# Reordering the weight splits and value copies of the seven-product feed-forward layers

## The edit

It moves Pool's last subtraction of each turn (w12 minus w11) ahead of the splits of pieces 2, 3 and 4, and the split of piece 1 ahead of the first subtraction, in both feed-forward layers. In the first block it also lets ACT copy the whole first half of the value product out of PSUM (512 columns in place of 2), has DVE read that copy in one instruction per tap in place of two, lets TensorE wait for that copy in place of the product of an earlier block, rounds pieces 2 and 3 of a following block after the Silu in place of before it, and lets DVE do the value taps ahead of the residual additions.

```diff
@@ -666,15 +666,17 @@
                 if k == 0:
                     pool.wait_ge(comb_split_ff, 2 * KB + 4)
                 pool.tensor_tensor(f_sum[:, :], w21, w22, ALU.add).then_inc(w_combined, 1)
+                pool.wait_ge(piece_rounded, 5 * k + 2)
+                lower(1, w12).then_inc(piece_split, 1)
                 pool.drain()
                 pool.tensor_tensor(w21, w11, w21, ALU.subtract).then_inc(w_combined, 1)
                 pool.drain()
                 pool.tensor_tensor(w11, f_sum[:, :], w11, ALU.subtract).then_inc(w_combined, 1)
-                for q, src in ((1, w12), (2, w11), (3, f_sum[:, :]), (4, w21)):
+                pool.drain()
+                pool.tensor_tensor(w12, w12, w11, ALU.subtract).then_inc(w_combined, 1)
+                for q, src in ((2, w11), (3, f_sum[:, :]), (4, w21)):
                     pool.wait_ge(piece_rounded, 5 * k + q + 1)
                     lower(q, src).then_inc(piece_split, 1)
-                pool.drain()
-                pool.tensor_tensor(w12, w12, w11, ALU.subtract).then_inc(w_combined, 1)
                 pool.drain()
                 for n, (q, src) in enumerate(((5, w12), (6, w22))):
                     pool.wait_ge(weights_rounded, t + n + 1)
@@ -720,15 +722,17 @@
                 if c == 0:
                     pool.wait_ge(parts["hidden2"][1], i * 8 - 4)
                 pool.tensor_tensor(w_sum, w21, w22, ALU.add).then_inc(w_combined, 1)
+                pool.wait_ge(piece_rounded, i * 10 + (5 * pair + 2))
+                lower(1, w12).then_inc(piece_split, 1)
                 pool.drain()
                 pool.tensor_tensor(w21, w11, w21, ALU.subtract).then_inc(w_combined, 1)
                 pool.drain()
                 pool.tensor_tensor(w11, w_sum, w11, ALU.subtract).then_inc(w_combined, 1)
-                for q, src in ((1, w12), (2, w11), (3, w_sum), (4, w21)):
+                pool.drain()
+                pool.tensor_tensor(w12, w12, w11, ALU.subtract).then_inc(w_combined, 1)
+                for q, src in ((2, w11), (3, w_sum), (4, w21)):
                     pool.wait_ge(piece_rounded, i * 10 + (5 * pair + q + 1))
                     lower(q, src).then_inc(piece_split, 1)
-                pool.drain()
-                pool.tensor_tensor(w12, w12, w11, ALU.subtract).then_inc(w_combined, 1)
                 pool.drain()
                 for n, (q, src) in enumerate(((5, w12), (6, w22))):
                     pool.wait_ge(weights_rounded, i * FF2_TILES + (t + n + 1))
@@ -1195,7 +1199,7 @@
                     else:
                         pe.wait_ge(weights_split, t + q - 4)
                     if q == 0 and k >= 2:
-                        pe.wait_ge(product_ready, f - 1)
+                        pe.wait_ge(part_copied, 4 * k - 4)
                     if q == 1 and k:
                         pe.wait_ge(quad_taken, 3 * k - 2)
                     if q == 2:
@@ -1851,7 +1855,7 @@
                 else:
                     act.wait_ge(tile_done, up_at(f) + 2)
                     act.activation(T[:, 3, cols(0)], own_bank(f), ACT.Copy, scale=tap(f, 1, 0))
-                    act.activation(T[:, 1, 510:512], own_bank(f)[:, 510:512], ACT.Copy).then_inc(part_copied, 1)
+                    act.activation(T[:, 1, cols(0)], own_bank(f), ACT.Copy).then_inc(part_copied, 1)
 
             plain_gated(0)
             plain_gated(1)
@@ -1865,8 +1869,10 @@
             last.then_inc(comb_rounded_ff, 1)
             for f in range(FF_PLAIN, FB):
                 if not follows_pair(f):
-                    for q in range(4):
-                        pair_round(f, q)
+                    pair_round(f, 0)
+                    pair_round(f, 1)
+                pair_round(f, 2)
+                pair_round(f, 3)
                 pair_copy(f, 0)
                 pair_round(f, 4)
                 pair_round(f, 5)
@@ -1886,9 +1892,6 @@
                     pair_round(f + 1, 1)
                 gate_tap(f, 1)
                 value_tap(f, 0)
-                if pair_follows(f):
-                    pair_round(f + 1, 2)
-                    pair_round(f + 1, 3)
                 act.wait_ge(taps_done, 2 * FF_PLAIN + f - FF_PLAIN + 1)
                 act.activation(T[:, 2, :], T[:, 2, :], ACT.Silu).then_inc(acted, 1)
                 if not pair_follows(f):
@@ -2605,8 +2608,8 @@
                     if behind is not None:
                         behind(n)
 
-            def plain_taps(f, branches=range(2)):
-                for c in branches:
+            def plain_taps(f):
+                for c in range(2):
                     u, slot = up_at(f) + c, 2 * (f % 2) + c
                     dve.wait_ge(tap_ready, 2 * f + c + 1)
                     for d in (1, 2):
@@ -2659,8 +2662,7 @@
             def pair_values(f, d):
                 if d == 1:
                     dve.wait_ge(part_copied, 4 * (f - FF_PLAIN) + 4)
-                dve.scalar_tensor_tensor(T[:, 3, d:512], own_bank(f)[:, 0:512 - d], tap(f, 1, d), T[:, 3, d:512], ALU.mult, ALU.add)
-                dve.scalar_tensor_tensor(T[:, 3, 512:S], T[:, 1, 512 - d:S - d], tap(f, 1, d), T[:, 3, 512:S], ALU.mult, ALU.add)
+                dve.scalar_tensor_tensor(T[:, 3, d:S], T[:, 1, 0:S - d], tap(f, 1, d), T[:, 3, d:S], ALU.mult, ALU.add)
                 dve.drain()
 
             def token_sum_ff(n):
@@ -2698,10 +2700,9 @@
             plain_gated(1)
             for n in (3, 4):
                 token_sum_ff(n)
-            plain_taps(2, range(1))
             for n in (1, 2):
                 split_sum_ff(n)
-            plain_taps(2, range(1, 2))
+            plain_taps(2)
             take_down(0, 0)
             inner_product(2, T[:, 0, :], T[:, 1, :])
             take_down(0, 1)
@@ -2716,15 +2717,15 @@
             for f in range(FF_PLAIN, FB):
                 pair_heads(f)
                 g = (f - 2) // 2
-                for n in range(KB):
-                    if not pair_follows(f):
-                        take_down(g, n)
+                for n in range(KB + 1):
                     if n < 2:
                         pair_values(f, n + 1)
                     if n == 2:
                         inner_product(f, T[:, 2, :], T[:, 3, :])
                     if n == 3:
                         inner_low(f, T[:, 2, :])
+                    if n < KB and not pair_follows(f):
+                        take_down(g, n)
             dve.wait_ge(parts["mem2"][0], 1)
             dve.tensor_tensor(m_lo[:, :, :], m_in[:, :, :], m_hi[:, :, :].bitcast(F32), ALU.subtract
                               ).then_inc(parts["mem2"][1], 1)
```

## The program it belongs to

```python
def causal_dwconv(u, w):   # depthwise, 3 taps, over positions
...
# first block, D_FF = 2816
h = rms_norm(x, g_ffn[l])
up = causal_dwconv(h @ w_up[l], conv_w_ffn[l])
gate, val = jnp.split(up, 2, axis=-1)
x = x + (jax.nn.silu(gate) * val) @ w_down[l]
...
# second block, width 4096
h = jnp.square(jax.nn.relu(x @ w_up[layer]))
x = layer_norm(DN_ALPHA * x + h @ w_down[layer], ln_ffn_g[layer], ln_ffn_b[layer])
```

## Where the time went without the edit

| what | value |
|---|---|
| median of 3 runs | 2953.36 us (2952.38 to 2954.79) |
| the profiled execution's own time | 2952.38 us |
| its span | 2950.6 us |
| TensorE matmul busy (PE) | 2784.5 us, 94% of the span |
| weight loads (PEld) | 2245.2 us, 76% |
| VectorE (DVE) | 1941.2 us, 66% |
| GpSimd (Pool) | 1443.7 us, 49% |
| ScalarE (ACT) | 1014.3 us, 34% |
| Pool's split of half a tile (L652) | 230 times, 1470 ns in the mean |
| DVE's residual addition (L2634) | 88 times, 1220 ns in the mean |
| one pair with its down projection, first block | 62.2 us, granted TensorE clock 1.00 |
| one group, second block | 83.0 us, granted TensorE clock 1.00 |

### One profiled run, no edit

How to read it: one execution, slowest core, us unless ns; L and a number is a source line. 1 busy time by engine, 2 the same in 40 slices (tenths; PEclk the granted TensorE clock), 3 DMA queues, 4 the chain that set the end, 5 groups by cost and what they waited for, 6 DMA issues and landing times.

```text
span 2950.6 us, 35312 instructions
## 1 busy us (share of the span) xinstructions
PE 2784.5 (94%) x12610; PEld 2245.2 (76%) x12610; DVE 1941.2 (66%) x2571; ACT 1014.3 (34%) x1878; POOL 1443.7 (49%) x912
## 2 busy tenths in 40 slices
PE   7999999999998999999999799999898999999996
PEld 4777878886776877777778677888675888888885
DVE  3888999998536656555556558888757534444437
ACT  3342300118413333333333446666513211222223
POOL 2432344441333566666664235655543556656661
PEclk9989999999999999999999899999898999999998
DMA  3211122221321111111112200000111111111111
GB/s 148 55 42 36 44 79 79 78 78 44 125 90 36 36 58 58 43 50 51 50 51 73 99 22 23 22 29 22 55 60 30 42 58 43 57 57 50 50 45 69
DMA packets 44473, 165.04 MB, mean 56 GB/s; under 512 B 4968, under 2 KB 5608, under 8 KB 43312
## 3 DMA queue, kind: packets, MB, share of 16 engines
q1 hardware_dynamic: 36160, 127.80, 14.0%
q10 hardware_dynamic: 8176, 35.43, 3.1%
HBM read 145.61 MB, written 16.78 MB: 55 GB/s over the span
## 4 chain that ended last, share of the span: by engine, by line
PE 65%; DVE 14%; issue 6%; POOL 5%; POOLq 4%; ACT 3%; DMA 1%; DVEq 1%; ACTq 0%; SPq 0%
PE dense L784 9%; PE dense L785 9%; PE dense L788 9%; POOL w_lo L652 4%; PE dense L1238 3%; PE dense L1239 3%; PE dense L1241 3%; PE side L1217 2%; PE side L1219 2%; PE side L1218 2%; PE dense L1284 2%; PE dense L1285 2%; PE dense L1286 2%; DVE stay L2812 2%; PE side L1411 2%
## 5 line engine op out<-in xcount | busy, mean ns | idle before, releaser
L580 POOL TENSOR_TENSOR w_hi<-raw,zero 128x1024 fp32r<-128x1024 f32 x105 | 212.8, 2027 | 743.3 <-PE dense L788 463.3
L652 POOL TENSOR_TENSOR w_lo<-raw,w_hi 128x512 fp32r<-128x512 f32 x230 | 337.4, 1470 | 302.6 <-ACT w_hi L1830 174.3
L784 PE MATMUL dense<-a_hi,w_hi 128*128 128x512 f32 x944 | 373.4, 395 | 10.2 <-POOL w_lo L582 3.2
L785 PE MATMUL dense<-a_lo,w_hi 128*128 128x512 f32 x944 | 369.5, 391 | 0.0
L788 PE MATMUL dense<-a_hi,w_lo 128*128 128x512 f32 x944 | 292.2, 391 | 0.0
L582 POOL TENSOR_TENSOR w_lo<-raw,w_hi 128x1024 fp32r<-128x1024 f32 x105 | 281.0, 2676 | 8.2
L784 PEld LDWEIGHTS dense<-a_hi,w_hi 128*128 128x128 f32 x944 | 178.4, 189 | 52.0 <-issue 6.2
L630 POOL TENSOR_TENSOR stick_weights<-stick_weights,stay 128x511 f32<-128x511 f32 (+2 forms) x144 | 133.5, 928 | 164.0 <-DVE stay L2812 164.0
L788 PEld LDWEIGHTS dense<-a_hi,w_lo 128*128 128x128 f32 x944 | 178.0, 189 | 37.8
L785 PEld LDWEIGHTS dense<-a_lo,w_hi 128*128 128x128 f32 x944 | 178.5, 189 | 35.6
L784 PE MATMUL dense<-b_hi,w_hi 128*128 128x512 f32 x480 | 187.6, 391 | 0.2
(11 more groups left out here) (382 smaller groups left out, 7319.1 us busy)
## 6 DMA issues: line engine op xcount, KB each, us to landing
raw<-in_w_stream SPq DMA_DIRECT2D x229, 512.0 KB, 3.6
x_in<-in_x_t SPq DMA_DIRECT2D x8, 512.0 KB, 7.6
spill_gate<-T ACTq DMA_DIRECT2D x8, 512.0 KB, 2.6
spill_part<-gates ACTq DMA_DIRECT2D x8, 512.0 KB, 2.6
back<-spill_gate ACTq DMA_DIRECT2D x8, 512.0 KB, 3.7
back<-spill_part ACTq DMA_DIRECT2D x8, 512.0 KB, 4.6
x_res<-in_x_t ACTq DMA_DIRECT2D x2, 2048.0 KB, 8.4
spill_x<-x_res ACTq DMA_DIRECT2D x1, 4096.0 KB, 14.3
```

What stands on the lines that cost most here:

```text
L580: pool.tensor_tensor(w_hi[:, r % 2, :], raw[:, r, :], zero[:, 0:1].broadcast_to([P, D]), ALU.add).then_inc(weights_rounded, 1)
L652: return pool.tensor_tensor(w_lo[:, s, half], src, w_hi[:, s, half].bitcast(F32), ALU.subtract)
L784: pe.matmul(o, w_hi[:, slot, w], hi[:, k, x], start=b == 0, stop=False)
L785: pe.matmul(o, w_hi[:, slot, w], lo[:, k, x], start=False, stop=False)
```

## Measured

The edit cost 1.0% of the run time.

The kernel became slower: 2981.3 us median (2979.29 to 2990.88, 4 runs) against 2952.87 us (2951.73 to 2954.79, 4 runs), ratio 1.0104 with a 95% interval of 1.0086 to 1.0122. (The ratio takes in nine further executions of the changed kernel; the mean of all 13 is 2983.9 us.) The prediction was 2943 us, faster.

What follows compares the result with a forecast made beforehand. The prediction took TensorE as the bound in the first block's feed-forward. It summed 16 us gained on ACT's copies, less 3 on Pool's chain and 2 in the second feed-forward, to 11 us gained: 2943 us, range 2936 to 2951.

Steps and rivals of the forecast that it cites:

- The step that failed: First block's feed-forward: ACT's 512 column copy, DVE's wider taps and later residual additions fit idle time; no us given.
- The term for Pool's chain: Second blocks, before piece 2: five Pool operations after the sum make TensorE pause 0.6 us for 0.3, ten times: 3 us lost.
- its strongest rival: Pool slows under DVE traffic, piece 2 comes 1.5 us late in ten pairs and seven groups: 2959 us; slower had chance 0.07.
- The copies' pauses: TensorE's idle 0.80 and 0.49 us per pair behind ACT's late rounding vanish: 1.6 us in each of ten second blocks, 16 gained.
- In the second feed-forward the new order: The pause of 0.80 plus 0.16 us gives way to 0.8 to 1.6 before piece 2: 2 us lost in seven groups.

## Afterwards

### Why the prediction was wrong

**The main cause.** The kernel became 28 us slower (2981.3 against 2952.87 us) because DVE's value taps of the first feed-forward now read their first half from SBUF, from ACT's copy, in place of PSUM, while Pool combines and splits weights in SBUF. With the copy still made but the first half read from PSUM again (and TensorE waiting for the earlier product again), the kernel took 2949.42 us; with the copy read in two narrow instructions it took 2986.12 us. So neither ACT's copying nor the width of the instruction makes the loss. The two engines hold each other up: a wide tap takes 1.28 us where Pool is idle and 2.1 to 3.2 us beside Pool, and Pool's subtraction and the split behind it take 2.08 and 2.24 us, in place of 1.55 and 1.72 with the value copy put back.

The Trainium skill, page "SBUF — State Buffer", section "Who interferes with whom", says that a DVE instruction with two SBUF inputs contends with a GpSimd instruction that reads SBUF, and that one with at most one SBUF input outside the two-port modes does not. The trace agrees: in the kernel before, the half whose first input is in PSUM took 0.75 us beside Pool's work, and the half with both inputs in SBUF 0.90 to 1.83 us; with the copy read in two narrow instructions such a half took up to 2.87 us. The page also says that the order of issue decides who is blocked. In the runs both paid with the wide taps, and mostly DVE with the narrow ones.

**The step that failed: "ACT's 512 column copy, DVE's wider taps and the later residual additions fit into idle time."** The first third is right (2949.42 us with the copy made). The wider taps do not fit. The trace of the kernel before had the price. Here L2662 is the half of a tap from PSUM, L2663 the half from SBUF (shortest, median and longest in ns):

```profile
L2662 DVE SCALAR_TENSOR_TENSOR T<-side,small,T x38: 740/748/751, 1025.5 to 1573.5; 128x511 f32<-128x511 f32 x19, 128x510 f32<-128x510 f32 x19
...
L2663 DVE SCALAR_TENSOR_TENSOR T<-T,small x38: 740/925/1833, 1026.1 to 1574.2; 128x512 f32<-128x512 f32 x38
```

The SBUF half took 0.74 us where Pool stood idle and more wherever Pool worked; the PSUM half took 0.75 us in both cases. The forecast put copy, taps and additions at nothing and gave no number for it. The later additions do not fit either behind such taps: TensorE waited 14.3 us for them in nine pairs, up to 1.95 us at once. With the additions alone put back ahead of the taps the kernel took 2961.92 us, 19.4 us less. With the value copy put back and the additions left late, no ordinary pair waited for them. So this part of the loss needs both.

**The term for Pool's chain was too small.** Pool's chain runs from the end of the sum w21 plus w22 to the end of the split of the third weight piece, piece 2, for which TensorE waits. The forecast added 7.7 us for it and a pause of 0.6 us (its terms end at 1153.6 and not at 1153.8, by which the pause would be 0.4). It was 9.25 us and a pause of 1.84 us. With the value copy put back it was 8.2 us and 0.78 us, so 0.5 us was mis-sized in any case and about 1 us came from DVE. Without Pool's new order but with the wide taps the kernel was no better, 2983.31 us: the pause moved to ACT's copies (1.89 us), because the subtraction that ACT waits for came 1.1 us later: it stood behind a split of 2.27 us in place of 1.73, and Pool waited 0.57 us for a rounding that the change had moved. The forecast did name a slow Pool beside DVE as its strongest rival, with 1.5 us at piece 2, a time of 2959 us and a chance of 0.07 for any slower outcome. That direction was right; the rival had neither the wait on the additions nor the clock.

**Pauses were priced at their own length.** The forecast, even in its slow case, counted no clock. After ten of 17 pauses of 1.8 us or more the granted clock fell from 2.4 to 1.2 GHz, and matmuls came 0.43 us apart in place of 0.23 until it rose. A pair with two such stretches took 67.5 us and one with a single stretch, but the same waits, 65.8 us. Nine more stretches than before, at about 1.7 us, are 15 us: half of what this stage lost (30 us). With the subtraction one place later, which left pauses of 1.33 and 0.50 us in a pair, there was no such stretch, and the kernel took 2954.94 us.

**What was right.** The copies' pauses of 0.80 and 0.49 us did vanish. They were worth less than forecast: the 18 waits before are nine pairs and not ten, and with the restarts 14.5 us and not 16. With DVE's reading back in PSUM a pair took 60.9 us in place of 62.2 and the first stage about 10 us less; 13 were forecast (16 on the copies less 3 on Pool's chain). In the second feed-forward the new order lost 0.7 us a group, between 4 and 5 us in seven groups; 2 were forecast (the pause there went from 0.80 to 1.48 us, and all seven from 6.7 to 11.0 us). Together these leave a gain of about 5 us where 11 were forecast; the timed runs of that variant show 3.5 us between the means (ratio 0.9988 to the kernel before) and 1.4 us between the medians.

**The sum of the loss.** TensorE's waits changed by +13.7 us on Pool's splits, +14.3 on the additions and -11.6 on the copies; the clock adds about 15 in this stage and the second feed-forward 4 to 5, in all 36, against 33.3 us between the two profiled spans. In the other stages less time was lost to half clock than before, by 4 us, so that over the whole span this loss grew from 72 to 83 us. Why it fell there is not traced; with it the sum comes to 32 us.

### What to carry to other kernels

When an operand of DVE moves from PSUM to SBUF, cost the instruction by executions in which Pool is busy too, not by its shortest one, and cost Pool's instructions again as well. Read the spread of a group (0.74 to 1.83 us here) as a warning: it was the same instruction alone and beside Pool. Where TensorE runs without gaps, one pause of about 2 us can cost more than its length, since the clock may fall after it (1.7 us each time here). Moving one instruction of Pool by one place split the pauses and gained 26 us.

### What the runs showed of the hardware

Who paid for the conflict changed with the instructions. Beside wide taps of 2.12 us (1.28 alone) Pool's subtraction took 2.08 us (1.29 alone), so both paid. Beside narrow ones of 1.59 and 1.78 us (0.74 alone) it took 1.54. The runs do not separate the length of the instructions from the order in which they were issued. A DVE instruction that read one input from PSUM took 0.74 to 0.75 us in all 38 cases, in 29 of them with Pool at work.

Pauses of equal length did not all cost the clock: after the change that of 1.84 us at 1161.49 was not followed by half clock, that of 1.83 us at 1224.47 was. With the subtraction one place later even a pause of 2.54 us was not.
